# Elementwise steps of projection and RWKV preparation issued on GpSimd instead of VectorE

### What does this kernel compute?

```python
h = rmsnorm(x) * (1 + scale) + shift
r, k, v, g_a, ... = split(h @ w_in)
r, k, v = token_shift(r, k, v)          # q + mu * (0.5 * (prev + next) - q)
decay = exp(-exp(-softplus(-w) - 0.5))  # w from a low-rank product of h, per direction
a = sigmoid(...)                        # the same, per direction
kk = k * kk_scale, normalised per head
kd = k * (1 + (a - 1) * ka_scale)
# per step and direction:
S = S * w_t - (S kk_t) (kk_t * a_t) + v_t k_t
y_t = S r_t
bonus = sum(r * kd * bonus_rk)
y = groupnorm(y_fwd + y_bwd) + bonus * v
u = concat(y * silu(g_a), conv branch) @ w_out
```

### What was edited?

It issues these steps on GpSimd instead of VectorE: the scaling of the normed input, the neighbour sum and the mixing of the token shift, the decay input, kk, the chunk-end columns, and in `c_back` kd, Qt, Kt, Kh, rkd and the sq product. GpSimd's form of a fused scalar-tensor-tensor is written as two instructions. The core of the diff:

```diff
-                        ts("dve", hb[:], xt[:], ss[:, 3:4], None, ALU.mult, None, [xt, ss], [hb])
+                        ts("pool", hb[:], xt[:], ss[:, 3:4], None, ALU.mult, None, [xt, ss], [hb])
...
-                            tt("dve", v3(nbt[:]), pp[:, :, 0:W_], pp[:, :, 2:W_ + 2], ALU.add, [pp], [nbt])
+                            tt("pool", v3(nbt[:]), pp[:, :, 0:W_], pp[:, :, 2:W_ + 2], ALU.add, [pp], [nbt])
...
-                            stt(dst[:], nbt[:], dcol(12 + q * 4 + cb), dst[:], ALU.mult, ALU.add, [nbt, dcols, dst], [dst])
+                            ts("pool", nbt[:], nbt[:], dcol(12 + q * 4 + cb), None, ALU.mult, None, [nbt, dcols], [nbt])
+                            tt("pool", dst[:], dst[:], nbt[:], ALU.add, [nbt, dst], [dst])
...
-                            ts("dve", lwd[:], tq[:], 2.0, -1.0, ALU.mult, ALU.add, [tq], [lwd])
+                            ts("pool", lwd[:], tq[:], 2.0, -1.0, ALU.mult, ALU.add, [tq], [lwd])
...
-                        stt(T_["kk"][:], k_[:], col(28 + cb), T_["rn"][:], ALU.mult, ALU.mult, [k_, cols, T_["rn"]],
-                            [T_["kk"]])
+                        ts("pool", T_["kk"][:], k_[:], col(28 + cb), None, ALU.mult, None, [k_, cols], [T_["kk"]])
+                        tt("pool", T_["kk"][:], T_["kk"][:], T_["rn"][:], ALU.mult, [T_["kk"], T_["rn"]], [T_["kk"]])
...
-                        ts("dve", tcl[:, 0:2], pi[:, 127:256:128], -C0, None, ALU.mult, None, [pi], [tcl])
-                        ts("dve", tcl[:, 2:4], pi[:, 127:256:128], C0, None, ALU.mult, None, [pi], [tcl])
+                        ts("pool", tcl[:, 0:2], pi[:, 127:256:128], -C0, None, ALU.mult, None, [pi], [tcl])
+                        ts("pool", tcl[:, 2:4], pi[:, 127:256:128], C0, None, ALU.mult, None, [pi], [tcl])
...
-                        ts("dve", kd[:], a_[:], col(32 + cb), dcol(24 + cb), ALU.mult, ALU.add, [a_, cols, dcols], [kd])
-                        tt("dve", kd[:], kd[:], k_[:], ALU.mult, [kd, k_], [kd])
+                        ts("pool", kd[:], a_[:], col(32 + cb), dcol(24 + cb), ALU.mult, ALU.add, [a_, cols, dcols], [kd])
+                        tt("pool", kd[:], kd[:], k_[:], ALU.mult, [kd, k_], [kd])
...
-                        tt("dve", f("Qt")[:], r_[:], E1[:], ALU.mult, [r_, E1], [f("Qt")])
+                        tt("pool", f("Qt")[:], r_[:], E1[:], ALU.mult, [r_, E1], [f("Qt")])
...
-                        tt("dve", f("Kt")[:], kd[:], E3[:], ALU.mult, [kd, E3], [f("Kt")])
+                        tt("pool", f("Kt")[:], kd[:], E3[:], ALU.mult, [kd, E3], [f("Kt")])
...
-                        tt("dve", f("Kh")[:], kd[:], E4[:], ALU.mult, [kd, E4], [f("Kh")])
+                        tt("pool", f("Kh")[:], kd[:], E4[:], ALU.mult, [kd, E4], [f("Kh")])
...
-                            tt("dve", rkd[:], r_[:], kd[:], ALU.mult, [r_, kd], [rkd])
+                            tt("pool", rkd[:], r_[:], kd[:], ALU.mult, [r_, kd], [rkd])
...
-                            tt("dve", T_["sq"][:], r_[:], kd[:], ALU.mult, [r_, kd], [T_["sq"]])
-                            stt(rkd[:], rkd[:], 1.0, T_["sq"][:], ALU.mult, ALU.add, [rkd, T_["sq"]], [rkd])
+                            tt("pool", T_["sq"][:], r_[:], kd[:], ALU.mult, [r_, kd], [T_["sq"]])
+                            tt("pool", rkd[:], rkd[:], T_["sq"][:], ALU.add, [rkd, T_["sq"]], [rkd])
...
-                        ts("dve", rkd[:], rkd[:], col(36 + cb), None, ALU.mult, None, [rkd, cols], [rkd])
+                        ts("pool", rkd[:], rkd[:], col(36 + cb), None, ALU.mult, None, [rkd, cols], [rkd])
```

### Where does the old version spend its time?

How to read it: one execution, slowest core, us unless ns; L and a number is a source line. 1 busy time by engine, 2 the same in 40 slices (tenths; PEclk the granted TensorE clock), 3 DMA queues, 4 the chain that set the end, 5 groups by cost and what they waited for, 6 DMA issues and landing times.

```text
span 8275.4 us, 119393 instructions; the slowest of 8 cores (8242.3 to 8275.4 us)
## 1 busy us (share of the span) xinstructions
PE 5232.7 (63%) x39976; PEld 4287.8 (52%) x39976; DVE 3618.2 (44%) x7928; ACT 2788.1 (34%) x6439; POOL 1145.9 (14%) x1669
## 2 busy tenths in 40 slices
PE   4477776776776776777777777687682143434333
PEld 1366666665665665666566666576582122222222
DVE  2444444444444444444444444444435443434343
ACT  2334444344443443444444434444431111111111
POOL 0111011011011111101101101101101012121112
PEclk7677777777776777777777777777675566666666
DMA  3000000000000000000000000000002322222211
GB/s 124 13 15 13 18 20 8 18 20 10 16 20 10 16 20 10 20 18 8 20 18 15 13 18 20 8 18 18 10 10 67 118 66 65 63 67 61 63 61 51
DMA packets 129352, 258.37 MB, mean 31 GB/s; under 512 B 44454, under 2 KB 70054, under 8 KB 125546
## 3 DMA queue, kind: packets, MB, share of 16 engines
q1 hardware_dynamic: 99948, 155.30, 6.2%
q0 software_dynamic: 28800, 95.44, 3.6%
HBM read 155.27 MB, written 95.43 MB: 30 GB/s over the span
## 4 chain that ended last, share of the span: by engine, by line
PE 46%; DVE 22%; ACT 13%; issue 12%; POOL 4%; DMA 2%; DVEq 1%; ACTq 0%; POOLq 0%; SPq 0%
PE ps L218 46%; ACT sb_tm_E L243 3%; DVE sb_XT L254 2%; POOL sb_catT L222 1%; DVE sb_fm_Kt L222 1%; DVE sb_tm_pi L514 1%; DVE sb_AakT L222 1%; DVE sb_gnY L228 1%; ACT sb_sgT L243 1%; DVE sb_Sf L232 1%; POOL sb_yo L222 1%; DVE sb_tm_tcol L226 1%; ACT sb_tm_a L243 1%; DVE sb_tm_kd L228 1%; DVEq L69 1%
## 5 line engine op out<-in xcount | busy, mean ns | idle before, releaser
L218 PE MATMUL ps<-sb_Zb,sb_XT 128*128 128x128 f32 x6400 | 987.0, 304 | 63.0 <-DVE sb_XT L254 46.3
L218 PE MATMUL ps<-sb_XT,sb_XM 128*128 128x128 f32 (+1 forms) x7040 | 1007.2, 289 | 0.0
L218 PEld LDWEIGHTS ps<-sb_Zb,sb_XT 128*128 128x128 f32 x6400 | 899.0, 215 | 110.5 <-issue 100.8
L218 PEld LDWEIGHTS ps<-sb_XT,sb_XM 128*128 128x128 f32 (+1 forms) x7040 | 924.1, 203 | 0.3 <-issue 0.3
L218 PE MATMUL ps<-sb_XM,sb_XT 128*128 128x128 f32 x6400 | 882.7, 283 | 0.0
L218 PEld LDWEIGHTS ps<-sb_XM,sb_XT 128*128 128x128 f32 x6400 | 821.8, 201 | 0.0
L252 ACT COPY sb_XM<-ps 128x512 f32<-128x512 f32 x640 | 374.6, 585 | 1218.5 <-PE ps L218 1218.0
L254 DVE COPY sb_XT<-ps 128x512 f32<-128x512 f32 x640 | 440.2, 688 | 606.9 <-PE ps L218 601.6
L252 ACT COPY sb_Zb<-ps 128x512 f32<-128x512 f32 x800 | 473.4, 592 | 528.2 <-PE ps L218 528.2
L218 PE MATMUL ps<-sb_hT,sb_w_bf 128*128 128x256 bf16 x2560 | 408.1, 313 | 132.4 <-DVE sb_sgT L222 91.9
L218 PE MATMUL ps<-sb_wo_bf,sb_catT 128*128 128x512 bf16 x640 | 242.0, 560 | 287.9 <-POOL sb_catT L222 287.9
(11 more groups left out here) (223 smaller groups left out, 10193.5 us busy)
## 6 DMA issues: line engine op xcount, KB each, us to landing
sb_xt<-xs SPq DMA_DIRECT2D x40, 512.0 KB, 4.3
sb_x<-xs SPq DMA_DIRECT2D x40, 512.0 KB, 4.4
ys<-sb_yo POOLq DMA_DIRECT2D x40, 512.0 KB, 3.0
sb_stg<-w_in SPq DMA_DIRECT2D x16, 1024.0 KB, 5.8
sb_stg<-w_ada SPq DMA_DIRECT2D x8, 1536.0 KB, 7.0
hT_d<-sb_hT POOLq DMA_DIRECT2D x20, 512.0 KB, 3.0
sg_d<-sb_sgT POOLq DMA_DIRECT2D x20, 512.0 KB, 2.9
bv_d<-sb_bvT POOLq DMA_DIRECT2D x20, 512.0 KB, 3.0
```

The source lines that it names most:

```text
L218: S.op("pe", lambda e: e.matmul(out, lhsT=lhsT, rhs=rhs, start=start, stop=stop, skip_group_check=True), reads=R, writes=W, inc=inc)
```

### How fast was the old version?

| What | Value |
|---|---|
| Measured, median | 8343.64 us |
| The profiled execution's own time | 8277.2 us |
| Its span, slowest core | 8275.4 us |
| PE busy | 5232.7 us (63%) |
| DVE busy | 3618.2 us (44%), 7928 instructions |
| ACT busy | 2788.1 us (34%) |
| POOL busy | 1145.9 us (14%), 1669 instructions |
| Mean granted TensorE clock | 0.713 of full |

### What was predicted before the run?

The prediction took TensorE's idle waits in its in-order queue for woven results as the bound, not one engine's busy time or GpSimd. Its terms, 240 + 40 - 160 = +120 us, gave 8450 us, range 8230 to 8700.

### Faster or slower?

Slower: a run takes 2.7% more time than it did.

The changed kernel takes 8549.16 us (median of 11 runs) where the kernel before takes 8319.75 us (10 runs). The ratio is 1.0269, 95% interval 1.0234 to 1.0303: it is slower.

What follows compares the result with a forecast made beforehand.

Steps and rivals of the forecast that it cites:

- rkd later: Second direction of each channel group: the serial GpSimd chain gives TensorE rkd some 3 us later, 80 times, +240 us.
- VectorE emptier: Woven preparation: less VectorE work shortens TensorE's waits for AakT and the XT copies, 80 to 160 us saved.
- first block: The first block's preparation, with no solver chain to hide it, adds an estimated 40 us.
- px stands behind the first direction's work on GpSimd: The first direction's GpSimd chain also fills the 13 us to the next px; no price given.
- 0.4 to 0.7 us for the scalings: Scalings in GpSimd's twelve-instruction chain to rkd: estimated 0.4 to 0.7 us each, from the cast's 398 ns.
- The two chunk-end columns behind px: The two tcol scalings now wait behind px on GpSimd and hold up ScalarE: 0.7 us more before rkd.
- The forecast's other side: If VectorE's queue paced the solver chain, 300 us go, under 150 come: 8150 us; faster by over 2%: 0.17.

### Why was the prediction right in its direction, and where its sum was off?

Forecast was 8450 us in a range of 8230 to 8700, by a sum of +120 us on 8343.64 us: 1.3% slower, with chances of 0.42 for within 2% and 0.41 for slower by over 2%. Measured were a ratio of 1.0269 and +194 us on comparable cores. So the range and the direction hold, and the size was underrated.

The main cause of the outcome is the one that the forecast named: the bonus product rkd ends a serial chain of twelve instructions on GpSimd, and TensorE's in-order queue stands at the matmul that reads it. With the four rkd steps alone back on VectorE the kernel takes 8281.14 us, 1.0004 times the kernel before [0.9992, 1.0016], and all else stays moved. What is left in that kernel is a cost and a gain that cancel: the token shift and the norm scaling on GpSimd, which cost 116 us in the 19 woven blocks, and the relief of VectorE, which gives 128.

| Term, in us | Forecast | Measured |
|---|---|---|
| rkd later (forecast for 80 groups, measured in the 76 woven ones) | +240 | +175 |
| VectorE emptier | -160 | -128 |
| token shift and norm scaling, woven blocks | none | +84 and +32 |
| first block | +40 | +31 |
| sum | +120 | +194 |

The 175 us are what went with the rkd steps put back, and the 128 us what the preparation then took less than before the change, so the two hold in this order only. Put back one at a time, the two chunk-end columns save 93 us, the token shift 96 and the rkd steps 201, more together than was lost, so these savings must not be added either. That the sum came within 74 us is in part luck: it had rkd 65 us too large and missed 116 us elsewhere.

- **The step that failed: the sum priced the preparation alone.** It had no term for the token shift and the norm scaling in the 19 woven blocks. The shift alone back on VectorE brought the projection from 60.9 to 56.5 us a block, 84 us, and the kernel to a ratio of 1.0138; with norm scaling and decay input too it was 1.0104. Where the chain works in bfloat16 it leaves a projection 1.8 us, and GpSimd's shift with its cast takes 3.2.
- **"rkd some 3 us later, 80 times: +240 us."** The mechanism and the 3 us held, the price of the delay was too large. In a group's second direction the matmul started 12.1 us after the end of the scan (the running sum pi) before the change and 15.2 us with it, 3.1 us later in the mean of the woven groups: 1.5 from bq on, 0.5 for the columns between px and bq, and 1.2 because px stands behind the first direction's work on GpSimd, which the forecast named and left without a price. Put back on VectorE, the four steps took 3.0 us of this away and 9.2 us from a block of four groups, 2.3 us a group: 175 us, and 13 us in the first block. They did it in two ways. TensorE's idle time fell by 121 us, although the wait for AakT came back from 225 to 335 us, and 63 us are the same matmuls in less time, at a mean granted clock of 0.75 instead of 0.73.
- **The credit for an emptier VectorE, 80 to 160 us.** Inside these bounds, though the sum took the upper one. With the change, TensorE's wait for AakT fell from 420 to 219 us and that for XT from 101 to about 1 us. With the rkd steps back on VectorE the preparation took 150.7 us a block against 157.4 us before the change, 128 us in 19 blocks (about 115 us against the 156.5 to 156.9 us of the other cores); it is a net, with the delays that stay there taken off. It also explains why moving the whole preparation back saved only 87 us: the relief went with it, and the token shift stayed.
- **"0.4 to 0.7 us for the scalings, from the cast's 398 ns."** Wrong for those with one operation: they take 923 ns; kd's with two takes 548 ns, inside the estimate. Given a second operation that adds 0.0, the four of the first kind (token shift, norm, kk, rkd) took about half the time, 478 ns for the shift's, and 72 us went. The products at 0.72 us were as forecast, and the twelve instructions took 8.9 us where about 9.5 were forecast.
- **The two chunk-end columns behind px, "0.7 us", were folded into the 3 us.** Alone back on VectorE they gave 93 us, a ratio of 1.0125: ScalarE's wait for them had risen from 217 to 440 us, in a queue that also carries the chain's copies. TensorE's waits for two of its results for the chain, UGn and Zb, rose from 248 to 415 us with the change, for which the forecast had no term; with the columns back they were 365 us, and with the whole preparation back 283. Which part of the kernel's time they carry, no run separates.
- **First block, 40 us.** It was 31 us, of which 24 are its RWKV preparation.

The forecast's other side, that the solver chain was paced by VectorE's queue and the kernel would take 8150 us, is half true: relief gives 128 us, but only where the chain on GpSimd is kept short, and even then the kernel is no faster than before.

The Trainium skill's page GPSIMD Engine Reference, section Elementwise — side-by-side cycle accounting, puts a two-input `tensor_tensor` on GpSimd at about 2.6 cycles an element. The trace agrees: a float32 product takes 2342 ns for 1024 columns (the output product yo) and 724 ns for 256 (bq), 2.1 ns for each column more, or 2.5 cycles at the page's 1.2 GHz.

### What carries over to other kernels?

Before work is moved to an idle engine, write down the longest serial run it will have there and which in-order queue waits for its end; the time taken off an engine that is 44% busy does not tell it. Move what nobody waits for soon, and leave the last steps before a matmul, and small steps that feed another engine's burst, where they can start at once: here four small steps were the difference between 2.7% slower and even. Even is all that was reached: a kernel with the rkd steps, the columns and the token shift together back on VectorE, and the rest on GpSimd, was not run, so whether the move can pay stays open. Price the move stage by stage at the shortest period in which a stage must keep up, not at its mean.

### What did the runs show of the hardware?

- On GpSimd, scaling 128x256 float32 by one column takes 923 ns with one operation and 478 ns with a second one that adds 0.0; 128x1024 into bfloat16 takes 2843 and 1118 ns.
- VectorE's products took longer here when they overlapped GpSimd's: the rkd product takes 414 ns beside an idle GpSimd and 858 ns beside a busy one, and GpSimd's Bt took 903 ns before the change and 752 ns after it, when VectorE's products had left. By the Trainium skill's SBUF — State Buffer, section Who interferes with whom, a VectorE instruction with two SBUF inputs contends with a GpSimd instruction that reads SBUF; these rows fit that.
- A wait can cost more than itself: of 184 us that went with the rkd steps, 63 were TensorE's busy time for the same matmuls, at a mean granted clock of 0.75 instead of 0.73. Eight float32 matmuls of 128x128 took 1.05 us at a granted clock of 1.00, and 1.91 us at 0.50 behind a wait of 11.5 us.
